# Stick-breaking attention with a softplus from absolute values, accumulated sums and five score banks

### What is the reference?

```python
z = jnp.einsum('bqhd,bkhd->bhqk', q[:, q0:k_end], k[:, :k_end]).astype(jnp.float32) * scale
causal = s_pos < t_pos
log_stay = jnp.where(causal, -jax.nn.softplus(z), 0.0)
later = lax.cumsum(log_stay, axis=3, reverse=True) - log_stay
w = jnp.where(causal, jnp.exp(jax.nn.log_sigmoid(z) + later), 0.0)
outs.append(jnp.einsum('bhqk,bkhd->bqhd', w.astype(v.dtype), v[:, :k_end]))
```

### What does the change do?

- Softplus is computed as max(z, 0) + ln(1 + exp(-|z|)): ScalarE takes |z| out of the score bank, then exp and ln; VectorE does max and add in one instruction. VectorE's min(z, 30) is gone.
- GpSimd adds the softplus of key blocks together before it splits them, so the sums over later keys take two matmuls per unit, whatever the number of later blocks, with a new constant matrix (-1 above the diagonal). Before it took two per later block: 2, 4 and 6 in the three units of a head.
- VectorE makes the low part of softplus one slot later, ahead of its other work of that slot; the sums come in TensorE's slot t-3, the exponential in t-4, the values in t-5. The stage has 41 slots, not 40.
- The scores go round five banks. The values of both heads of a pair accumulate in one bank, with a stationary of 128 columns in which the other head's half is zero; ScalarE and VectorE move it out once for a pair, on 128 partitions, not twice on 64.

```diff
# ScalarE
+                if 1 <= t <= U:
+                    u = t - 1
+                    n = unit(u)[3]
+                    act.wait_ge(z_done, u + 1)
+                    if u >= 2:
+                        act.wait_ge(sp_max, u - 1)
+                    e = ze[:, u % 2, 0:n]
+                    link(nc.scalar.activation(e, ZB[u % 5][:, 0:n], ACT.Abs))
+                    link(nc.scalar.activation(e, e, ACT.Exp, scale=-1.0))
+                    nc.scalar.activation(e, e, ACT.Ln, bias=1.0).then_inc(ln_done, 1)
...
-                    act.wait_ge(z_min, u + 1)
-                    link(nc.scalar.activation(ze[:, u % 2, 0:n], ze[:, u % 2, 0:n], ACT.Exp))
-                    nc.scalar.activation(ze[:, u % 2, 0:n], ze[:, u % 2, 0:n], ACT.Ln, bias=1.0).then_inc(ln_done, 1)
...
# GpSimd
+                    f = sp_f32(u)
+                    if blocks[0] == 3:
+                        added += 1
+                        nc.gpsimd.tensor_tensor(f[:, 2 * P:3 * P], f[:, 2 * P:3 * P], f[:, 0:P], ALU.add).then_inc(sp_acc, 1)
+                        pool.wait_ge(sp_acc, added)
+                    elif blocks[0] == 1:
+                        added += 1
+                        nc.gpsimd.tensor_tensor(f[:, P:3 * P], f[:, P:3 * P], sp_f32(u - 2)[:, P:3 * P],
+                                                ALU.add).then_inc(sp_acc, 1)
+                        pool.wait_ge(sp_acc, added)
+                    nc.gpsimd.tensor_scalar(spb[:, 0, o:o + n], f, 1.0, 0.0, ALU.mult, ALU.add).then_inc(sp_hi, 1)
...
# VectorE
-                    nc.vector.tensor_scalar(ze[:, u % 2, 0:n], banks[2 + u % 4][:, 0:n], 30.0, None,
-                                            ALU.min).then_inc(z_min, 1)
...
-                    nc.vector.tensor_tensor(spf[:, u % 2, 0:n], banks[2 + u % 4][:, 0:n], ze[:, u % 2, 0:n],
-                                            ALU.max).then_inc(sp_max, 1)
+                    nc.vector.scalar_tensor_tensor(out=sp_f32(u), in0=ZB[u % 5][:, 0:n], scalar=0.0,
+                                                   in1=ze[:, u % 2, 0:n], op0=ALU.max, op1=ALU.add).then_inc(sp_max, 1)
...
# TensorE
-                    pe.wait_ge(w_exp, t - 2)
+                    pe.wait_ge(w_exp, t - 3)
...
-                        last = mm(OBS[hp][0:DH, P * a:T], vv[:, j % 2, b, a, DH * hp:DH * (hp + 1)],
-                                  ww[:, u % 2, c, o:o + T - P * a],
-                                  start=(a == 3 and s == 0), stop=(a == 0 and s == 2), skip_group_check=True)
+                        last = mm(OB[:, P * a:T], vv[:, j % 2, b, a, DH * hp:DH * hp + P],
+                                  ww[:, u % 2, c, o:o + T - P * a], start=(hp == 0 and a == 3 and s == 0),
+                                  stop=(hp == 1 and a == 0 and s == 2), skip_group_check=True)
...
-                for b in range(3, blocks[-1], -1):
-                    nb = T - P * b
-                    o = sp_at(b, hp)
-                    for s in range(2):
-                        mm(dst[:, n - nb:n], nones_r, spb[:, s, o:o + nb], start=False, stop=False, skip_group_check=True)
+                later = {3: 3, 1: 2, 0: 1}[blocks[0]]
+                nb = T - P * later
+                o = sp_at(later, hp)
+                m = nones_r if blocks[0] == 0 else nst_r
+                for s in range(2):
+                    mm(dst[:, n - nb:n], m, spb[:, s, o:o + nb], start=False, stop=False, skip_group_check=True)
...
-            for t in range(U + 4):
+            for t in range(U + 5):
                 fill(ATT_FILL[t])
                 for n, k in OUT_SLOT.get(t, ()):
                     out_step(0, n, k)
-                if 4 <= t < U + 4:
-                    values(t - 4)
+                if 5 <= t < U + 5:
+                    values(t - 5)
                 if t < U and t % 2 == 0:
                     z_scores(t)
-                if 2 <= t < U + 2:
-                    later_sums(t - 2)
+                if 3 <= t < U + 3:
+                    later_sums(t - 3)
```

More of the change, by code:

```diff
@@ L57 @@
 B_ORDER = [0, 2, 4, 1, 3, 5]
-C_NTRI, C_MASK, C_ID, C_NONE, C_D0, C_D1, C_D2, C_E = 0, 128, 256, 384, 512, 768, 896, 1024
-C_ALL = 1536
+C_NST, C_NTRI, C_MASK, C_ID, C_NONE, C_D0, C_D1, C_D2, C_E = 0, 128, 256, 384, 512, 640, 896, 1024, 1152
+C_ALL = 1664
+C_R = 5 * P
 CS_FROM = C_ID
@@ L73, in constants @@
     c[:, C_ID:C_ID + P] = p == q
+    c[:, C_NST:C_NST + P] = -1.0 * (p < q)
     c[:, C_NTRI:C_NTRI + P] = -1.0 * (p >= q)
@@ L103, in build @@
         cs = sb("cs", [P, C_ALL - CS_FROM])
-        cr = sb("cr", [P, 4 * P], F32R)
+        cr = sb("cr", [P, C_R], F32R)
         hT = sb("hT", [P, KT, T])
@@ L124, in build @@
         OB = banks[6]
-        OBS = (banks[6], banks[7])
-        cst_nat = hT[:, 7, :]
+        ZB = (banks[2], banks[3], banks[4], banks[5], banks[7])
+        vv_gap = ar[:, 12288:15360].rearrange("p (n x d) -> p n x d", n=4 * TT, x=3)[:, :, 1, :]
+        cst_nat = hT[:, 6:8, :].rearrange("p k t -> p (k t)")[:, 0:C_R]
         ident = cs[:, C_ID - CS_FROM:C_ID - CS_FROM + P]
         nones = cs[:, C_NONE - CS_FROM:C_NONE - CS_FROM + P]
-        ntri_r, mask_r, ident_r, nones_r = (cr[:, c:c + P] for c in (C_NTRI, C_MASK, C_ID, C_NONE))
+        nst_r, ntri_r, mask_r, ident_r, nones_r = (cr[:, c:c + P] for c in (C_NST, C_NTRI, C_MASK, C_ID, C_NONE))
         def gain(norm, k):
@@ L139, in build @@
         qk = ar[:, 8192:12288].rearrange("p (b x s t) -> p b x s t", b=2, x=2, s=2)
[L140 to L144, removed]
+        vv = ar[:, 12288:15360].rearrange("p (b s k f) -> p b s k f", b=2, s=2, k=TT)
+        spb = ar[:, 15360:20480].rearrange("p (s n) -> p s n", s=2)
+        ww = ar[:, 20480:22528].rearrange("p (b s t) -> p b s t", b=2, s=2)
+        qm = ar[:, 15360:17408].rearrange("p (s f t) -> p s f t", s=2, f=2)
+        am = ar[:, 17408:19456]
         pmT = ar[:, 19456:21504].rearrange("p (s k t) -> p s k t", s=2, k=2)
@@ L209, in build @@
         vt_ready, vt_tr, v_hi, v_lo = sem("vt_ready"), sem("vt_tr"), sem("v_hi"), sem("v_lo")
+        vv_zero = sem("vv_zero")
         ms_done, mmx, mexp, mpn, mt_done, mpt_hi, mpt_lo, mav, mo_hi, mo_ev = (sem(n) for n in (
             "ms_done", "mmx", "mexp", "mpn", "mt_done", "mpt_hi", "mpt_lo", "mav", "mo_hi", "mo_ev"))
-        z_done, z_min, ln_done, sp_max, sp_hi, sp_lo, cum_done, w_exp, wt_hi, wt_lo, av_done, o_hi, o_ev = (sem(n) for n in (
-            "z_done", "z_min", "ln_done", "sp_max", "sp_hi", "sp_lo", "cum_done", "w_exp", "wt_hi", "wt_lo", "av_done",
+        z_done, ln_done, sp_max, sp_acc, sp_hi, sp_lo, cum_done, w_exp, wt_hi, wt_lo, av_done, o_hi, o_ev = (sem(n) for n in (
+            "z_done", "ln_done", "sp_max", "sp_acc", "sp_hi", "sp_lo", "cum_done", "w_exp", "wt_hi", "wt_lo", "av_done",
             "o_hi", "o_ev"))
@@ L247, in unit, with sp_f32, vv_heads, by_head @@
             return j, i % 2, blocks, sum(T - P * a for a in blocks)
+        def sp_f32(u):
+            hp, blocks, n = unit(u)[1:]
+            return (sq if blocks[0] == 3 else spf)[:, hp, 0:n]
         def in_unit(a):
             return P if a == 2 else 0
+        def vv_heads(j, s):
+            return vv[:, j % 2, s].rearrange("p k (x d) -> p k x d", x=3)[:, :, 0::2, :]
+        def by_head(ap):
+            return ap.rearrange("p k (h d) -> p k h d", h=2)
         def sp_at(a, hp):
@@ L258, in build @@
         MEM_FILL = [(0, 5), (5, 10), (10, 15), (15, 20), (20, 24)]
-        ATT_FILL = [(24 + 4 * t, 28 + 4 * t) if t < UP * (PAIRS - 1) else None for t in range(U + 4)]
+        ATT_FILL = [(24 + 4 * t, 28 + 4 * t) if t < UP * (PAIRS - 1) else None for t in range(U + 5)]
         MEM_FILL.append(None)
@@ L309, in build @@
         OUT_FILL = [(N_OUTA + x, k) for ks in (OUT_KS[0][:6], OUT_KS[0][6:7]) for x in range(2) for k in ks]
-        OUT_PER_SLOT = (1, 1, 1, 1, 1, 2, 2, 2, 1, 2)
+        OUT_PER_SLOT = (1, 1, 1, 1, 1, 1, 2, 2, 1, 1, 2)
         OUT_SLOT = {UP * (PAIRS - 1) + i: OUT_FILL[sum(OUT_PER_SLOT[:i]):sum(OUT_PER_SLOT[:i + 1])]
@@ L401, in _ @@
             sp.dma_start(cs[:], cst[:, CS_FROM:C_ALL]).then_inc(ld_cst, 16)
-            sp.dma_start(cst_nat, cst[:, 0:4 * P]).then_inc(ld_cst, 16)
+            sp.dma_start(cst_nat, cst[:, 0:C_R]).then_inc(ld_cst, 16)
             sp.dma_start(m_nat, mem[0].rearrange("(t p) d -> p t d", p=P)).then_inc(ld_mem, 16)
@@ L484, in squares @@
                     ins.then_inc(ss_add, 1)
+            nc.gpsimd.memset(vv_gap.bitcast(F32), 0.0).then_inc(vv_zero, 1)
             squares(0)
-            for t in range(U + 3):
-                if t >= 3:
-                    u = t - 3
+            added = 0
+            for t in range(U + 4):
+                if t >= 4:
+                    u = t - 4
                     n = unit(u)[3]
@@ L503, in _ @@
                     if u >= UP:
-                        pool.wait_ge(cum_done, u - 1)
+                        pool.wait_ge(cum_done, u - 3)
                     if u == 0:
```

(63 more changed lines are left out.)

4 lines of the change are left out of this document (2 added, 2 removed).

### What does the profiler show before the change?

How to read it: one execution, slowest core, us unless ns; L and a number is a source line. 1 busy time by engine, 2 the same in 40 slices (tenths; PEclk the granted TensorE clock), 3 DMA queues, 4 the chain that set the end, 5 groups by cost and what they waited for, 6 DMA issues and landing times.

```text
span 1331.9 us, 17048 instructions
## 1 busy us (share of the span) xinstructions
PE 1241.4 (93%) x6047; PEld 1013.4 (76%) x6047; DVE 821.9 (62%) x1277; ACT 541.9 (41%) x888; POOL 87.6 (7%) x108
## 2 busy tenths in 40 slices
PE   4889999979999999999999897877999999999998
PEld 4767777757788888878887676765878888887886
DVE  4866777765677777752256665555467777775225
ACT  5544444534444444431154432333444444443122
POOL 0201222222100000000020000000300000000000
PEclk9999999999999999999999897898999999999999
DMA  7412111203333333322231131210333333332542
GB/s 221 128 32 64 48 48 48 64 1 95 93 97 94 94 94 94 94 95 99 102 116 47 33 95 32 64 48 9 103 92 97 94 94 94 96 105 83 156 125 84
DMA packets 183892, 112.43 MB, mean 84 GB/s; under 512 B 20062, under 2 KB 176030, under 8 KB 183838
## 3 DMA queue, kind: packets, MB, share of 16 engines
q1 hardware_dynamic: 183838, 111.72, 28.3%
HBM read 107.51 MB, written 2.10 MB: 82 GB/s over the span
## 4 chain that ended last, share of the span: by engine, by line
PE 72%; issue 11%; DVE 10%; ACT 3%; POOL 3%; DMA 1%; SPq 0%; POOLq 0%; DVEq 0%; ACTq 0%
PE bank L1260 15%; PE bank L1262 14%; PE bank L1261 14%; PE bank L1544 7%; PE bank L1517 7%; PE bank L1412 2%; DVE w_lo L817 2%; PE bank L1413 2%; PE bank L1414 2%; PE bank L1530 2%; POOL ar L495 2%; PE bank L1557 1%; PE bank L1666 1%; POOL ar L507 1%; ACT af L598 1%
## 5 line engine op out<-in xcount | busy, mean ns | idle before, releaser
L1260 PE MATMUL bank<-y_hi,w_hi 128*128 128x512 f32 x928 | 366.8, 395 | 5.2 <-DVE w_lo L817 2.5
L1261 PE MATMUL bank<-y_lo,w_hi 128*128 128x512 f32 x928 | 362.6, 391 | 0.0
L1262 PE MATMUL bank<-y_hi,w_lo 128*128 128x512 f32 x928 | 362.6, 391 | 0.0
L528 ACT ACTIVATE w_hi<-raw 128x1024 fp32r<-128x1024 f32 x186 | 196.3, 1055 | 332.8 <-PE bank L1262 158.7
L817 DVE TENSOR_TENSOR w_lo<-raw,w_hi 128x1024 fp32r<-128x1024 f32 x188 | 229.6, 1221 | 158.6 <-ACT w_hi L528 155.6
L1260 PEld LDWEIGHTS bank<-y_hi,w_hi 128*128 128x128 f32 x928 | 175.1, 189 | 44.6 <-issue 8.6
L1262 PEld LDWEIGHTS bank<-y_hi,w_lo 128*128 128x128 f32 x928 | 175.0, 189 | 37.3
L1261 PEld LDWEIGHTS bank<-y_lo,w_hi 128*128 128x128 f32 x928 | 175.1, 189 | 36.4 <-issue 1.0
L1517 PE MATMUL bank<-ar,w_hi 128*128 (+1 forms) x288 | 88.8, 389 | 0.8 <-DVE af L1045 0.8
L1544 PE MATMUL bank<-w_hi,ar 128*128 128x512 f32 x288 | 77.1, 390 | 0.8 <-DVE af L1045 0.8
L1045 DVE TENSOR_TENSOR af<-bank,rT 128x512 f32<-128x512 f32 x88 | 60.5, 687 | 27.3 <-PE bank L1262 27.2
(11 more groups left out here) (183 smaller groups left out, 1639.8 us busy)
## 6 DMA issues: line engine op xcount, KB each, us to landing
raw<-in_a_ffn_up SPq DMA_DIRECT2D x44, 512.0 KB, 3.7
raw<-in_b_ffn_up SPq DMA_DIRECT2D x44, 512.0 KB, 3.7
raw<-in_a_ffn_down SPq DMA_DIRECT2D x22, 512.0 KB, 3.2
raw<-in_b_ffn_down SPq DMA_DIRECT2D x22, 512.0 KB, 3.5
raw<-in_a_w_in SPq DMA_DIRECT2D x20, 512.0 KB, 3.7
raw<-in_w_kv_shared SPq DMA_DIRECT2D x12, 512.0 KB, 3.8
raw<-in_a_w_out SPq DMA_DIRECT2D x8, 512.0 KB, 3.7
raw<-in_b_w_in SPq DMA_DIRECT2D x8, 512.0 KB, 3.7
```

The costliest lines, as they stand in the source:

```text
L528: nc.scalar.activation(w_hi[:, m % SPLIT, :], raw[:, m % RAW, :], ACT.Copy).then_inc(hi_done, 1)
L1260: mm(bank, w[0], y[0][:, k, :], start=(k == 0), stop=False)
L1261: mm(bank, w[0], y[1][:, k, :], start=False, stop=False)
L1262: last = mm(bank, w[1], y[0][:, k, :], start=False, stop=(k == KT - 1))
```

### What were the times without the change?

| what | before |
|---|---|
| time, median of 3 runs | 1330.59 us (1329.93 to 1332.84) |
| the profiled execution's own time, and its span | 1333.66 us, 1331.9 us |
| TensorE matmul busy | 1241.4 us, 93% of the span |
| VectorE busy | 821.9 us, 62% |
| ScalarE busy | 541.9 us, 41% |
| GpSimd busy | 87.6 us, 7% |
| mean granted TensorE clock | 0.98 |

### What was expected?

The prediction took TensorE's own work to bound 128 to 263 us and, in the last pair, its wait for softplus's low part to cost time; 8 - 1 + 6 + 1 = 14 us off 1330.6 gave about 1317 us, range 1310 to 1324.

### What happened to the run time?

The kernel now needs 1.2% less time.

The changed kernel takes 1315.26 us (median of 4 runs, 1312.7 to 1317.49) against 1330.26 us (median of 4, 1329.69 to 1332.84) for the kernel before. The ratio is 0.9883, 95% interval 0.9858 to 0.9908: 15.0 us, or 1.2%, faster. The profiled execution took 1317.49 us, with a span of 1315.7 us and a mean granted clock of 0.976.

The account below looks back on a forecast made before the run.

Parts of the forecast that it names:

- 6 us for TensorE's wait in the last pair: Last pair, 263 to 300 us: of TensorE's 7.8 us idle ending with softplus's low part, 6 us should go.
- 1 us at the end: Last pair: one move of the values at the end instead of two saves 1 us.
- The step that failed: From 128 to 263 us, TensorE busy 131.5 of 135 us, VectorE 101.6: TensorE's own work sets the time.
- The 8 us for the later sums: Bound stretch: fewer later-sums matmuls save about 0.85 us a head, over ten heads about 8 us.
- The 1 us for the wider stationary: The wider stationary of the values may give back about 1 us of the saving.
- The 7 us in the last pair: 263 to 300 us: 6 us of TensorE's wait for the low part, plus 1 us for one values move, saved.
- The extra pass on ScalarE: One more ScalarE pass per slot; ScalarE, busy 66 of 135 us, was said to have room for it.
- The rival of the prediction: ScalarE reloads its table between absolute value and exp in 36 slots, about 1 us each: about 1350 us; slower given 0.05.

### Why the time fell, and which step of the prediction failed

The prediction was 1317 us, as a sum of 8 us for matmuls of the later sums taken off TensorE, 1 us back for the wider values stationary, 6 us for TensorE's wait in the last pair, and 1 us at the end. The time, 1315.3 us, is in its range. The main cause is another than the largest term says, and that the sum came so near is in part luck: the stage gained 18.6 us and not 14, and the profiled execution lost 2.5 us in the second layer, which the change does not touch.

Two names are used below. The bound stretch is the time from the first scores matmul to the first output projection matmul of the last pair (145.1 us before, 135.1 us after); the last pair is the time from there to the last values matmul (38.6 and 30.0 us).

**The main cause is the new softplus, and in it that ScalarE starts without VectorE.** With only the new softplus the kernel took 1317.1 us (ratio 0.9886, 0.9864 to 0.9907), the gain of the full change (0.9883, 0.9858 to 0.9908); of the 18.6 us of the stage it has 14.9. With the order of before put back into that kernel, the pass left off but ScalarE released by VectorE at the place of the min, it took 1334.9 us, and the gain was gone. With a VectorE pass of the min's size put back instead, but nobody waiting for it, it took 1321.6 us. So 4.5 us at most hang on the pass taken off VectorE (2.5 us of them in the last pair, none in the bound stretch), and the whole gain of the softplus hangs on the overlap.

**The step that failed: "TensorE is busy 131.5 of 135 us and VectorE only 101.6, so TensorE's own work sets the time."** Busy time did not tell which engine sets the time in the bound stretch. In the kernel before, a unit goes round a ring within one slot: VectorE's min, exp and ln on ScalarE, VectorE's max, the high part on GpSimd, VectorE's low part, and then the next min. VectorE was busy 97.9 of 130 us and stood still for another 16.6 us for ln and 14.1 us for the high part, both of them work that it had set going itself in that slot; ScalarE waited 51.6 us for the min and 2.0 us for TensorE. Four runs show that this ring held TensorE up. With only the new softplus, the same 797 matmuls took 140.5 us in the bound stretch and not 145.1, and ScalarE then waited 42.0 us for TensorE. With VectorE as busy as before (76% of the time) but ScalarE free to start, they took 140.4 us; with VectorE less busy (84.1 of 130 us) but ScalarE held back, 146.6 us. And with only the accumulated sums the kernel lost 15.8 us (1348.3 us): 51 matmuls less in the bound stretch gained nothing, and GpSimd's add, with which VectorE's wait for the high part grew from 14.1 to 27.4 us, cost time. The Trainium skill says the like of the other half of the reading: Perfetto Trace Analysis, section Identifying the Most-Contended Engine, calls the busy share of matmuls a poor measure and names the share of weight loads. The traces agree: matmuls that were 97% busy (126.6 of 130 us) still went through faster, and the weight loads left more room to see, 78% (101.1 of 130 us) before and 81% (101.9 of 126 us) with only the new softplus.

**The 8 us for the later sums: right only behind the softplus, and sized too large.** With everything but the accumulated sums the bound stretch took 140.8 us, with them 135.1 us: 5.7 us. The size was too large for two reasons. It came from durations that overlap the next matmul: from start to start six matmuls took 0.80 us and not 1.08, and four 0.47 and not 0.68, while two take 0.36 or 0.24 us, so a head saves 0.67 us and not 0.85. And it counted ten heads, where the bound stretch lost 51 matmuls (786 to 735), as many as 8.5 heads lose.

**The 1 us for the wider stationary: small, as forecast, but not run alone.** The values of a unit with blocks 3 and 2, six matmuls, took 0.53 us from start to start before and 0.69 us after where sums follow them, and 0.74 and 0.78 us where scores follow. Those of the other units, three matmuls each, took as long as before. Half of ten heads at each is 1.0 us, an estimate from these four figures. The pipeline with a later low part, five banks and one values bank, on top of the new softplus, took 140.8 us in the bound stretch and 30.5 us in the last pair, against 140.5 and 28.3 us without it. As it moves 11 matmuls from the one to the other (797 to 786), only the sum of both compares: 171.3 against 168.8 us, 2.5 us longer. In whole kernels that is 1320.3 and 1317.1 us, whose intervals (0.9893 to 0.994 and 0.9864 to 0.9907) just overlap.

**The 7 us in the last pair: the size was near, the reason was not.** The last pair is 8.6 us shorter. The prediction put this down first to the low part made a slot later, and also to the min that VectorE loses and to its stops. With the low part in its old place and the new softplus it is 10.3 us shorter, and with the old softplus and all the rest of the change only 0.5 us (with a granted clock of 0.86 at 263 to 300 us, so a part of what it lost there may be the clock's). The ring of a slot was max, high part, low part, min, exp and ln, 4.36 us from max to max, and a stop of TensorE at its end; moving one station of it a slot on did not open it as long as the exponentials waited for VectorE.

**The extra pass on ScalarE: no cost, as forecast.** The rival of the prediction had ScalarE reload its table. The traces list a table load as an instruction of its own, 1.28 us long: the kernels before and after have five each, and none of them lies between 100 and 310 us. With only the new softplus, 0.63 us lie between the start of the absolute value and the start of exp (269.08 to 269.71 us), and the absolute value itself takes 0.59 us. The Trainium skill, ScalarE: Activation LUTs, section Table sets: the hidden batching unit, says that cheap functions such as abs are in every set; the trace agrees.

The accumulated sums lose 15.8 us alone and gain about 5 us on top of the rest (5.7 us of it in the bound stretch, 0.5 us in the last pair; 1320.3 us without them and 1315.3 us with them). Both come from one fact. A part that takes work from an engine pays only while that engine sets the time; a part that lengthens a stop costs only while the stop lies in the ring that sets it.

What stays open: how much of the 15.8 us comes from the lower clock that TensorE was granted in that kernel (0.96 against 1.00 at 128 to 263 us), and what the wider stationary, the five banks and the later low part are worth each.

### What carries over to other kernels?

Before you say which engine sets the time in a software pipeline, look at what each stop of an in-order engine waits for. Busy time and stops always add up to the whole window, so their sum proves nothing. A stop for work that the engine itself set going in the same slot is part of the slot's length, as much as the engine's own work; a stop behind which the other engines wait for a third one costs nothing. Look for a ring of engines that hand one unit round within a slot, and give its first step to the engine that would otherwise wait, even if that engine does more work in all. Measure the parts of a combined change apart: here one part had nearly the whole gain, and another would have been thrown away if it had been tried first.

### What did the runs show of the hardware that was not expected?

- A VectorE subtraction of two SBUF operands, 128x512, took 0.69 us in most places and 0.98 us when a GpSimd copy of 128x384 ran beside it (286.86 us on VectorE and 286.79 us on GpSimd, in the kernel before). GpSimd's copy of 128x512 took 0.62 us alone and 1.00 us beside VectorE (211.19 us). In the kernel before, the low part of softplus of 512 columns took 1.04 us on the mean in the bound stretch; with only the new softplus, which shifts the two against each other, 0.69 us. Why they hold each other up was not tested.
- A kernel with less work on TensorE was granted a lower clock: with only the accumulated sums TensorE had 72 matmuls less in all, waited 15.9 us for other engines at 128 to 273 us (3.1 us at 128 to 258 us before), and was granted 0.96 at 128 to 263 us where it had 1.00 before. That the waits brought the clock down is likely but was not tested apart.
